# Gate tiles and their dots moved from the scan to the merge gates' fills, and an early phase reordered tile by tile

## The chip, the cores and the metric

The kernel runs as one program on the 8 cores of one Trainium2 chip. Every core computes its own 256 of the 2048 tokens, with no exchange between cores, and reads what it needs of the earlier tokens itself. The time is device microseconds of the slowest core. The profile is that of the slowest core (core 6 of the profiled execution), and the spans of all eight cores are listed too.

## What is computed

One layer with adaptive norm, two attention branches and a gated merge, all float32:

```
mod = silu(c) @ ada_w + ada_b;  shift, scale, gate = split(mod, 3)
h = rms_norm(x, g_norm) * (1 + scale) + shift
qa, ka, va, ga, qb, kb, vb, gb, za, zm = split(h @ w_in)
ya = sliding_window_attention_with_sinks(qa, ka, va) * silu(ga)
log_alpha = log_sigmoid(za @ w_alpha + b_alpha) / 16
yb = rms_norm(gated_linear_attention(qb, kb, vb, log_alpha), g_head) * silu(gb)
merged = sigmoid(zm_a) * (ya @ w_br_a) + sigmoid(zm_b) * (yb @ w_br_b)
out = rms_norm(x + gate * (merged @ w_out), g_final)
```

The modulation needs 24 dot products per partition: for each of 24 tiles of `ada_w` (128 x 1024, 512 KB), every row times silu(c). Tiles 8 to 15 give the scale, 0 to 7 the shift, 16 to 23 the gate. The gate multiplies only the last product, at the very end.

## The kernel before

Everything is written by hand for each engine: five queues of instructions in a fixed order, with semaphores between them. SyncE (SP) issues nearly all DMAs in one queue, in order; a DMA that waits holds back all behind it.

The program has four stages.

- **Early phase.** SP loads the scale tiles (`ada_scale`), blocks of x (`xr_raw`), the key weights (`wkz_raw`) and the shift tiles (`ada_shift`), some in pairs (`ADA_TILES`). VectorE (DVE) makes a dot of each (`dot_c`, L1030, a multiply by the row `c_silu` that sums along the row). `scale_of` and `shift_of` turn the sums into `gscale` and `shift`. TensorE (PE) multiplies the first six blocks by scaled key weights (`keys_plain`, L575) and the shift by the weights (`key_shift`, L612), whose last piece needs the last shift tile. DVE rounds the masks for the decay sums (`later_r`, `upto_r`, `suffix_r`, `all_r`, L1126 to L1132) between two shift groups.
- **Scan.** For pairs of earlier blocks (loop over p, `scan_step`) PE makes keys (`keys`, three products of rounded and rest parts, L547 to L549), the transposed low-rank part (`za_transpose`, L625), decay logits (L634), decay sums (L651 to L659) and outer products (`outer`, L676). Each depends on DVE: `low_rank` (L1143) before the logits, `log_decay` (`la`, L1152, and `la_lo`, L1157) before the sums. ScalarE (ACT) makes the logarithms (L1611 to L1613) and the rounded parts of the columns (`cols_high`, L1551), DVE their rests (`cols_low`, L1072). In steps p = 4, 5, 6 and 8 DVE also makes two of the eight gate dots, between `keys_read` and `log_decay`:

```
                else:
                    j = min(2 * p - 8, 6)
                    gate_sum(j)
                    gate_sum(j + 1)
                log_decay(p - 1, lambda: key_totals(p - 2))
```

The gate tiles lie in six slots of the space of `w_hi`, which the panels of weights take later.
- **Own fills.** The 13 panels of weights come in 52 quarters of 512 KB (`w_raw`, a ring of 8). ACT makes the rounded part of each (`w_high`, L1583) and DVE the rest (`w_low`, L1194), and PE multiplies (`own_fill`). The order is `ORDER`: qa, k, v, qb, ga, vb, s, gb, then eight fills of the merge gates ("zm", panels 5 to 8, quarters 20 to 35), eight of the branch projections ("br", quarters 36 to 43). A quarter's DMA waits until PE has used the quarter 8 before it (`used_up`).
- **End.** The output product, the gate row (`gate_rows`, L693, spread by PE), the residual and the last norm.

The attention's buffers are `v_win`, `probs` and `probsT`; it ends with `attend(3)` (`pv_full`) before the zm fills. `c_silu` lies in `tmp`, which the gates' tanh overwrites.

Of the kernel before, what the change touches and what calls it, by code (L numbers as in the profile page):

```python
# [14 lines left out]
P = 128  # L15
D = 1024
# [3 lines left out]
KB = D // P  # L20
# [22 lines left out]
GATE_SLOT = (0, 1, 2, 3, 0, 1, 4, 5)  # L43
# [13 lines left out]
ADA_TILES = ((0, 1), (2, 3), (4, 5), (6,), (7,))  # L57
# [27 lines left out]
def build(nc, ada_t, x_rows, x_cols, x_own, wkz_in, w_in, w_alpha, sinks, final_g,  # L85
# [57 lines left out]
    gate_tiles = place("gate_tiles", [P, 6, D], at=w_hi_at)  # L143
# [40 lines left out]
    vb = put("vb", [P, TB, 512])  # L184
    final_row = put("final_row", [P, D])

# [53 lines left out]
    small = place("small", [P, 280])  # L240
# [10 lines left out]
    for name, n in TABLES.items():  # L251
# [7 lines left out]
    c_tanh, c_two = cell(KB), cell(KB)  # L259
# [9 lines left out]
    assert used[0] <= 280, used  # L269
# [9 lines left out]
        tanh_c c_two_ready c_full_row c_ready block_turned block_copied wkz_scaled_ready scale_summed shift_summed gate_summed gscale_ready shift_ready wkz_hi_ready wkz_ready kzrow_full kzrow_ready  # L279
# [13 lines left out]
     tanh_c, c_two_ready, c_full_row, c_ready, block_turned, block_copied, wkz_scaled_ready, scale_summed, shift_summed, gate_summed, gscale_ready, shift_ready, wkz_hi_ready, wkz_ready, kzrow_full, kzrow_ready,  # L293
# [116 lines left out]
    with block:  # L410
# [3 lines left out]
        def _(sp):  # L414
# [52 lines left out]
            sp.dma_start(tables[:, TABLES_FIRST:], tables_in[:, TABLES_FIRST:]).then_inc(consts_loaded, 16)  # L467
            rows(4)
            ada(ada_shift, 0, shift_loaded, 1)
            ada(ada_shift, 0, shift_loaded, 2)  # L470
            ada(ada_shift, 0, shift_loaded, 3)
            ada(ada_shift, 0, shift_loaded, 4)
# [13 lines left out]
            for p in range(3, OWN):  # L486
# [5 lines left out]
                for j in (2 * p - 6, 2 * p - 5):  # L492
                    gate(j)
# [48 lines left out]
        def _(pe):  # L542
# [399 lines left out]
            pe.wait_ge(masks_ready, 1)  # L942
# [7 lines left out]
            keys(6, range(4, KB))  # L950
            keys(7, range(2))
# [11 lines left out]
            for p in range(4, PAIRS):  # L963
# [24 lines left out]
                ("zm", 7): [gate_rows],  # L988
# [12 lines left out]
        def _(dve):  # L1001
# [26 lines left out]
            def dot_c(tile, at, done):  # L1028

                V.scalar_tensor_tensor(tile, tile, 0.5, c_silu[:], ALU.mult, ALU.mult, accum_out=mod[:, at:at + 1]).then_inc(done, 1)  # L1030

            def scale_of(i):
# [7 lines left out]
                link(V.tensor_tensor(gscale[:, these], mod[:, 8 + k:8 + k + n], mod_col[:, 8 + k:8 + k + n], ALU.add))  # L1040
                V.scalar_tensor_tensor(gscale[:, these], gscale[:, these], 1.0, norm_col[:, these], ALU.add, ALU.mult).then_inc(gscale_ready, n)
# [49 lines left out]

# [27 lines left out]
            for i in range(len(ADA_TILES)):  # L1119
                key_weights_low(i)  # L1120
# [819 lines left out]
```

## Time and profile before

| | us |
|---|---|
| median of three runs | 338.05 (337.31 to 354.24) |
| profiled execution, its time | 339.12 |
| its span, slowest core (6) | 337.3 |
| spans of the cores | 331.2 to 337.3 |
| PE busy | 312.9 (93%) |
| DVE busy | 214.2 (64%) |
| ACT busy | 172.8 (51%) |
| chain that ended last: PE, DVE, DMA | 69%, 11%, 10% |
| read from HBM | 57.95 MB |

The span lies 1.8 us below the time of the same execution: that is what surrounds the program. A busy share is over the whole span; in the last 200 us PE hardly rests. "Idle before, releaser" in brackets is the time that an engine waited before an instruction, and what ended the wait.

### The profile page before, as it was taken

To read this page: it belongs to the slowest core of one execution; us is meant where nothing else is said; L and a number is where in the kernel's file an instruction comes from. 1 tells how busy PE (TensorE), PEld (TensorE's weight loads), DVE (VectorE), ACT (ScalarE), POOL (GpSimd) and SP (SyncE) were. 2 spreads that over 40 slices of the span, in tenths; PEclk is the share of its full clock that TensorE was granted. 3 is DMA by queue.
4 is the path that set the end of the run, shared out by engine and by line. 5 is a ranking of instruction groups with operands and counts; after the bars stand their busy time and mean duration, and the time that the engine had idled before them with its cause. 6 is when DMAs were issued, how large, how long until landed. Compare 5 with 4: busy or idle time off the path is not lost.

```text
span 337.3 us, 4688 instructions; the slowest of 8 cores (331.2 to 337.3 us)
## 1 busy us (share of the span) xinstructions
PE 312.9 (93%) x1756; PEld 248.9 (74%) x1756; DVE 214.2 (64%) x444; ACT 172.8 (51%) x324; POOL 19.3 (6%) x17
## 2 busy tenths in 40 slices
PE   4968988799969999999999999999999999999992
PEld 4957766755738666777899877887778888888892
DVE  1363985738366879884647498656477446667734
ACT  2457626768335655644552675704544537545323
POOL 0000000000000000000000111100000000234131
PEclk9999999999996999999999999999999999999999
DMA  7999974417984299200163370055364365856003
GB/s 179 320 311 330 331 274 136 180 64 228 275 297 179 67 329 355 111 0 2 30 221 128 123 246 5 0 205 166 131 249 116 142 243 184 319 183 247 4 0 124
DMA packets 16554, 59.30 MB, mean 176 GB/s; under 512 B 1890, under 2 KB 2068, under 8 KB 16404
## 3 DMA queue, kind: packets, MB, share of 16 engines
q1 hardware_dynamic: 15972, 57.44, 50.2%
q10 hardware_dynamic: 560, 1.57, 1.7%
q8 instruction: 14, 0.23, 0.3%
q14 instruction: 8, 0.07, 0.1%
HBM read 57.95 MB, written 1.05 MB: 175 GB/s over the span
## 4 chain that ended last, share of the span: by engine, by line
PE 69%; DVE 11%; DMA 10%; ACT 3%; SPq 3%; issue 2%; DVEq 0%; ACTq 0%
PE bank L547 16%; PE bank L549 16%; PE bank L548 16%; PE bank L676 11%; DMA ada_shift<-in_ada_t 7%; DMA gate_tiles<-in_ada_t 3%; DVE ada_shift L1030 3%; SPq L434 2%; DVE w_lo L1194 1%; PE bank L784 1%; PE bank L658 1%; PE bank L575 1%; DVE wkz_lo L1047 1%; SPq L417 1%; PE bank L651 1%
## 5 line engine op out<-in xcount | busy, mean ns | idle before, releaser
L1194 DVE TENSOR_TENSOR w_lo<-w_raw,w_hi 128x1024 fp32r<-128x1024 f32 x52 | 63.5, 1255 | 28.6 <-ACT w_hi L1583 28.4
L1583 ACT ACTIVATE w_hi<-w_raw 128x1024 fp32r<-128x1024 f32 x52 | 52.5, 1052 | 3.3 <-DMA w_raw<-in_w_panels 3.3
L547 PE MATMUL bank<-w_hi,h_hi 128*128 128x512 f32 x112 | 44.9, 401 | 0.0
L549 PE MATMUL bank<-w_hi,h_lo 128*128 128x512 f32 x112 | 43.8, 391 | 0.0
L548 PE MATMUL bank<-w_lo,h_hi 128*128 128x512 f32 x112 | 43.7, 390 | 0.0
L676 PE MATMUL bank<-xr_raw,kd 128*128 128x512 f32 x64 | 28.8, 592 | 0.0
L547 PEld LDWEIGHTS bank<-w_hi,h_hi 128*128 128x128 f32 x112 | 21.0, 188 | 4.7 <-issue 0.7
L549 PEld LDWEIGHTS bank<-w_hi,h_lo 128*128 128x128 f32 x112 | 21.0, 188 | 4.5
L548 PEld LDWEIGHTS bank<-w_lo,h_hi 128*128 128x128 f32 x112 | 21.1, 188 | 4.0
L676 PEld LDWEIGHTS bank<-xr_raw,kd 128*128 128x128 f32 x64 | 11.6, 190 | 11.6 <-issue 11.5
L547 PE MATMUL bank<-h_hi,w_hi 128*128 128x256 f32 (+1 forms) x64 | 19.2, 300 | 0.0
L549 PE MATMUL bank<-h_hi,w_lo 128*128 128x256 f32 (+1 forms) x64 | 18.5, 289 | 0.0
L548 PE MATMUL bank<-h_lo,w_hi 128*128 128x256 f32 (+1 forms) x64 | 18.5, 289 | 0.0
L547 PE MATMUL bank<-wkz_hi,xt_hi 128*128 128x272 f32 x56 | 17.6, 314 | 0.1
L549 PE MATMUL bank<-wkz_hi,xt_lo 128*128 128x272 f32 x56 | 17.0, 304 | 0.0
L518 POOL TENSOR_TENSOR gt_lo<-gt_plain,gt_hi 128x512 fp32r<-128x512 f32 x4 | 5.1, 1282 | 208.0 <-ACT gt_hi L1723 208.0
L548 PE MATMUL bank<-wkz_lo,xt_hi 128*128 128x272 f32 x56 | 17.0, 304 | 0.0
L1030 DVE SCALAR_TENSOR_TENSOR ada_scale<-ada_scale,c_silu 128x1024 f32<-128x1024 f32 x8 | 9.5, 1221 | 11.7 <-DMA ada_scale<-in_ada_t 7.3
L676 PE MATMUL bank<-xr_raw,kd_odd 128*128 128x512 f32 x32 | 14.4, 592 | 0.0
L575 PE MATMUL bank<-wkz_scaled,xt_raw 128*128 128x272 f32 x48 | 12.0, 397 | 2.3 <-ACT wkz_scaled L1545 2.3
L547 PE MATMUL bank<-w_hi,m_hi 128*128 128x512 f32 (+1 forms) x40 | 14.1, 352 | 0.0
L549 PE MATMUL bank<-w_hi,m_lo 128*128 128x512 f32 (+1 forms) x40 | 13.9, 348 | 0.0
(259 smaller groups left out, 692.7 us busy)
## 6 DMA issues: line engine op xcount, KB each, us to landing
w_raw<-in_w_panels SPq DMA_DIRECT2D x52, 512.0 KB, 4.9
xr_raw<-in_x_rows SPq DMA_DIRECT2D x12, 512.0 KB, 11.6
gate_tiles<-in_ada_t SPq DMA_DIRECT2D x8, 512.0 KB, 9.2
xt_raw<-in_x_cols SPq DMA_DIRECT2D x7, 512.0 KB, 9.6
ada_shift<-in_ada_t SPq DMA_DIRECT2D x3, 1024.0 KB, 17.6
ada_scale<-in_ada_t SPq DMA_DIRECT2D x2, 1024.0 KB, 16.5
xt_raw_more<-in_x_cols SPq DMA_DIRECT2D x3, 512.0 KB, 14.1
h_raw<-in_x_own SPq DMA_DIRECT2D x1, 1280.0 KB, 8.7
```

The lines of the kernel that those rows point to most:

```text
L417: sp.dma_start(dst[:, k:k + n, :], ada_t[8 * group + k:8 * group + k + n].rearrange("j p d -> p j d")).then_inc(loaded[i], 16)
L434: sp.dma_start(rows_of(s), x_rows[s]).then_inc(rows_landed(s)[0], 16)
L518: T(gt_lo[:, 2 * t:2 * t + 2], gt_plain[:, 2 * t:2 * t + 2], gt_hi[:, 2 * t:2 * t + 2].bitcast(F32), ALU.subtract).then_inc(gt_ready, 1)
L547: mm(o, a_hi, b_hi, start=start, stop=False)
L548: mm(o, a_hi, b_lo, start=False, stop=False)
L549: return mm(o, a_lo, b_hi, start=False, stop=stop)
L575: last = mm(key_bank(s)[:, :KZ], xt_early[s][:, k * P:(k + 1) * P], wkz_scaled[:, k, :], start=k == 0, stop=k == KB - 1)
L651: mm(c_acc[:].rearrange("p (i n) -> p i n", i=2), all_r[0:n, :], earlier[:].unsqueeze(1).to_broadcast([n, 2, 256]), start=True, stop=False ...
L676: last = mm(o, kd_of(p)[:, i, a], rows_of(s)[:, b], start=s == 0, stop=s == PREFIX - 1)
L1030: V.scalar_tensor_tensor(tile, tile, 0.5, c_silu[:], ALU.mult, ALU.mult, accum_out=mod[:, at:at + 1]).then_inc(done, 1)
L1194: V.tensor_tensor(w_lo[:, r], w_raw[:, r], w_hi[:, r].bitcast(F32), ALU.subtract).then_inc(w_ready, 1)
L1583: A(w_hi[:, q % RING], w_raw[:, q % RING], ACT.Copy).then_inc(w_hi_ready, 1)
```

## The change

1. The gate tiles lie in four slots over the attention's buffers (`gate_tiles` at `scan_rows_at`). SP issues their DMAs among the quarters 20 to 35 (`GATE_BEHIND`): tiles 0 to 3 once the attention is done (`pv_full`), tile j from 4 on once dot j - 4 is made (`gate_summed`).
2. The eight dots leave the scan and stand one by one in DVE's zm part. They read a copy `c_late` of the silu row, which ACT makes before `tmp` is overwritten; it lies where `final_row` will be, whose load now waits for all dots.
3. `gate_rows` on PE moves behind br fill 1, the copy of its result on ACT behind br fill 2.
4. Scale and shift tiles 2 to 5 are loaded and summed one by one; the second half of `wkz_raw` is issued before scale tiles 4 and 5, shift tile 2 before block 4. `gscale` takes one instruction per tile instead of two per group. On DVE two shift groups stand before the rests of the key weights.
5. The masks leave the shift part and stand behind `cols_low(6)`; PE waits for them later. `cols_high(7)` and `cols_low(7)` stand behind the first decay's chain.

```diff
-GATE_SLOT = (0, 1, 2, 3, 0, 1, 4, 5)
+GATE_SLOTS = 4
+GATE_BEHIND = {20: (0, 1), 22: (2, 3), 28: (4,), 31: (5,), 32: (6,), 35: (7,)}
...
-ADA_TILES = ((0, 1), (2, 3), (4, 5), (6,), (7,))
+ADA_TILES = ((0, 1), (2,), (3,), (4,), (5,), (6,), (7,))
...
+    c_late = place("c_late", [P, D], at=final_at)
+    gate_tiles = place("gate_tiles", [P, GATE_SLOTS, D], at=scan_rows_at)
...
             def gate(j):
...
+                if j < GATE_SLOTS:
+                    sp.wait_ge(pv_full, UNITS)
+                else:
+                    sp.wait_ge(gate_summed, j - GATE_SLOTS + 1)
+                sp.dma_start(gate_tiles[:, j % GATE_SLOTS, :], ada_t[16 + j]).then_inc(gate_loaded[j], 16)
...
-                for j in (2 * p - 6, 2 * p - 5):
-                    gate(j)
...
             for q in range(RING, QUARTERS):
                 quarter(q)
+                for j in GATE_BEHIND.get(q, ()):
+                    gate(j)
                 if q == 4 * P_BR[1] + 3:
                     sp.wait_ge(yT_full, 8)
+                    sp.wait_ge(gate_summed, KB)
...
-            pe.wait_ge(masks_ready, 1)
             za_transpose(0)
...
             keys(6, range(4, KB))
+            pe.wait_ge(masks_ready, 1)
             keys(7, range(2))
...
-                else:
-                    j = min(2 * p - 8, 6)
-                    gate_sum(j)
-                    gate_sum(j + 1)
                 log_decay(p - 1, lambda: key_totals(p - 2))
...
             gate_output(1)
+            gate_sum(0)
             normalise_output()
+            gate_sum(1)
             for n in range(2, 8):
                 splits(("zm", n))
                 if 3 <= n < 7:
                     y_low(n + 1)
+                gate_sum(n)
...
             log_terms(0)
             low_rank_high(1)
+            cols_high(7)
             log_decay_high(0)
...
             own_queries(0)
+            act.wait_ge(shift_summed, KB)
+            A(c_late[:], c_silu[:], ACT.Copy).then_inc(c_kept, 1)
             splits(("qb", 0))
```

SP's queue where the zm quarters are issued. Before, the quarters 20 to 31 stand in three rows of four:

```order
L443 DMA w_raw<-in_w_panels 128x1024 [waits w_used] x3
L443 DMA w_raw<-in_w_panels 128x1024 [waits acc_full]
L443 DMA w_raw<-in_w_panels 128x1024 [waits w_used] x3
L443 DMA w_raw<-in_w_panels 128x1024 [waits acc_full]
L443 DMA w_raw<-in_w_panels 128x1024 [waits w_used] x3
L443 DMA w_raw<-in_w_panels 128x1024 [waits acc_full]
```

Now, from quarter 28 to quarter 35:

```order
L446 DMA w_raw<-in_w_panels 128x1024 [waits w_used]
L453 DMA gate_tiles<-in_ada_t 128x1024 [waits gate_summed]
L446 DMA w_raw<-in_w_panels 128x1024 [waits w_used] x2
L446 DMA w_raw<-in_w_panels 128x1024 [waits acc_full]
L453 DMA gate_tiles<-in_ada_t 128x1024 [waits gate_summed]
L446 DMA w_raw<-in_w_panels 128x1024 [waits w_used]
L453 DMA gate_tiles<-in_ada_t 128x1024 [waits gate_summed]
L446 DMA w_raw<-in_w_panels 128x1024 [waits w_used] x2
L446 DMA w_raw<-in_w_panels 128x1024 [waits acc_full]
L453 DMA gate_tiles<-in_ada_t 128x1024 [waits gate_summed]
```

Gate tiles 4 to 7 stand behind quarters 28, 31, 32 and 35, so quarters 29 to 31 stand behind a wait for the first gate dot, and 33 to 35 behind one for the third.

DVE after the keys of the first blocks, at the start of the scan's first decay. Before:

```order
L1072 TENSOR_TENSOR xt_lo<-xt_raw,xt_hi 128x1024 [waits xt_hi_ready]
L1072 TENSOR_TENSOR xt_lo_more<-xt_raw_more,xt_hi_more 128x1024 [waits xt_hi_ready]
L1143 TENSOR_TENSOR zaT<-bank,zaT 16x256 [waits zaT_hi_ready]
L1152 SCALAR_TENSOR_TENSOR la<-bank,lscr 128x512 [waits log_ready]
L1157 TENSOR_TENSOR la_lo<-la,la_hi 128x512 [waits la_hi_ready]
```

Now (`xt_lo` is block 6, `xt_lo_more` block 7; the rms steps of two blocks stand where the second "..." is):

```order
L1076 TENSOR_TENSOR xt_lo<-xt_raw,xt_hi 128x1024 [waits xt_hi_ready]
L1143 CAST later_r<-tables 128x128
...
L1148 TENSOR_SCALAR all_r<-ones 128x128
L1156 TENSOR_TENSOR zaT<-bank,zaT 16x256 [waits zaT_hi_ready]
L1165 SCALAR_TENSOR_TENSOR la<-bank,lscr 128x512 [waits log_ready]
...
L1170 TENSOR_TENSOR la_lo<-la,la_hi 128x512 [waits la_hi_ready,rs_ready]
L1076 TENSOR_TENSOR xt_lo_more<-xt_raw_more,xt_hi_more 128x1024 [waits xt_hi_ready]
```

The rest of block 7 moved from before the second low-rank part to behind `la_lo`, and the masks came in ahead of that part.

DVE in the zm part, from the normalised output to fill 3. Before:

```order
L1371 TENSOR_TENSOR yb<-yb,small 128x1024 [waits o_gated,dve_step]
L1194 TENSOR_TENSOR w_lo<-w_raw,w_hi 128x1024 [waits w_hi_ready] x4
L1332 SCALAR_TENSOR_TENSOR y_lo<-bank,tables,y_hi 128x256 [waits yT_hi_ready]
```

Now:

```order
L1380 TENSOR_TENSOR yb<-yb,small 128x1024 [waits o_gated,dve_step]
L1033 SCALAR_TENSOR_TENSOR gate_tiles,small<-gate_tiles,c_late 128x1024 [waits gate_loaded1]
L1207 TENSOR_TENSOR w_lo<-w_raw,w_hi 128x1024 [waits w_hi_ready] x3
L1033 SCALAR_TENSOR_TENSOR gate_tiles,small<-gate_tiles,c_late 128x1024 [waits gate_loaded2]
L1207 TENSOR_TENSOR w_lo<-w_raw,w_hi 128x1024 [waits w_hi_ready]
L1341 SCALAR_TENSOR_TENSOR y_lo<-bank,tables,y_hi 128x256 [waits yT_hi_ready]
```

A dot stands before the rests of quarters 28 to 30 and another before that of quarter 31; dot 0 stands ahead of the normalised output.

## Rows read from the trace of the kernel before

**Rows 1.** Spans and mean granted clock of four cores.

```profile
core 0: 334.1 us, clock 0.985
core 1: 331.2 us, clock 0.994
core 2: 336.1 us, clock 0.982
core 6: 337.3 us, clock 0.988
```

**Rows 2.** Timeline, core 6: start, length, instruction, idle before and releaser.

```profile
96.03 1.23 DVE L1030 SCALAR_TENSOR_TENSOR gate_tiles<-gate_tiles,c_silu 128x1024 f32<-128x1024 f32 x1 [3.56 <-DMA gate_tiles<-in_ada_t]
...
100.81 0.79 PE L651 MATMUL bank<-earlier,all_r 33*128 33x512 f32 x1 [2.99 <-DVE la_lo L1157]
...
127.07 0.47 PE L634 MATMUL bank<-w_al,zaT 81*128 81x256 f32 x2 [0.64 <-DVE zaT L1143]
```

**Rows 3.** Core 6, issue to landing of gate tiles 0, 1 (issued 84.8, 85.6).

```profile
DMA to landing us min/median/max: 11.2/11.4/11.7
```

**Rows 4.** Windows, core 6: stretch, busy times, clock (PEclk), DMA share.

```profile
100.00:110.00 10.00, 9.19 (x36) 7.57 (x37) 6.93 (x19) 5.96 (x13) 0.00 (x0) 0.66 0.51 187
```

**Rows 5.** Timeline of PE on core 1, its waits between 80 and 200 us.

```profile
104.86 0.47 PE L634 MATMUL bank<-w_al,zaT 81*128 81x256 f32 x2 [0.41 <-DVE zaT L1143]
112.05 0.49 PE L651 MATMUL bank<-earlier,all_r 33*128 33x512 f32 x1 [0.27 <-DVE la_lo L1157]
120.75 0.47 PE L634 MATMUL bank<-w_al,zaT 81*128 81x256 f32 x2 [0.64 <-DVE zaT L1143]
```

**Rows 6.** Windows of PE alone on core 0: stretch, busy, clock, DMA share.

```profile
60.00:70.00 10.00, 9.80 (x50) 0.83 0.33 129
...
90.00:100.00 10.00, 9.06 (x41) 1.00 0.86 306
100.00:110.00 10.00, 9.60 (x55) 1.00 0.63 212
110.00:120.00 10.00, 9.73 (x52) 1.00 0.65 195
120.00:130.00 10.00, 9.36 (x41) 1.00 0.98 304
```

**Rows 7.** Timeline of DVE, core 6: first shift dot, masks, last shift step.

```profile
33.54 1.23 DVE L1030 SCALAR_TENSOR_TENSOR ada_shift<-ada_shift,c_silu 128x1024 f32<-128x1024 f32 x1 [5.41 <-DMA ada_shift<-in_ada_t]
...
43.26 0.42 DVE L1126 TENSOR_TENSOR w_al<-w_al_raw,w_al_hi 17x256 fp32r<-17x256 f32 x1
...
44.39 1.22 DVE L1030 SCALAR_TENSOR_TENSOR ada_shift<-ada_shift,c_silu 128x1024 f32<-128x1024 f32 x1
...
49.54 0.16 DVE L1056 TENSOR_TENSOR small<-small,tables 128x1 f32<-128x1 f32 x1
```

**Rows 8.** Core 6, issue to landing of shift tiles 6, 7 (issued 26.4, 28.6).

```profile
DMA to landing us min/median/max: 17.9/18.4/18.9
```

**Rows 9.** Timeline, core 6: ACT and PE where the scan begins.

```profile
56.59 1.06 ACT L1551 ACTIVATE xt_hi_more<-xt_raw_more 128x1024 fp32r<-128x1024 f32 x1 [1.15 <-PE bank L575]
...
60.31 0.48 PE L634 MATMUL bank<-w_al,zaT 81*128 81x256 f32 x2 [1.76 <-DVE zaT L1143]
...
62.13 0.29 PE L547 MATMUL bank<-wkz_hi,xt_hi_more 128*128 128x272 f32 x1
```

**Rows 10.** DMA issues of the page: count, KB each, median us to landing.

```profile
w_raw<-in_w_panels SPq DMA_DIRECT2D x52, 512.0 KB, 4.9
```

**Rows 11.** Timeline, core 6: DVE beside fills zm 2, 3; start of zm 4.

```profile
252.19 0.17 DVE L1013 TENSOR_SCALAR small<-small 128x8 f32<-128x8 f32 x1
...
256.78 3.50 DVE L1194 TENSOR_TENSOR w_lo<-w_raw,w_hi 128x1024 fp32r<-128x1024 f32 x3 [1.07 <-ACT w_hi L1583]
262.23 1.23 DVE L1194 TENSOR_TENSOR w_lo<-w_raw,w_hi 128x1024 fp32r<-128x1024 f32 x1 [1.95 <-ACT w_hi L1583]
...
260.59 0.48 PE L547 MATMUL bank<-w_hi,h_hi 128*128 128x512 f32 x1
```

More of the change, by code:

```diff
@@ L239, in build @@
     gates = (product, gate_b[:].rearrange("p (i k) n -> p i (k n)", i=TB))
-    small = place("small", [P, 280])
+    small = place("small", [P, 288])
     assert cursor[0] <= nc.sbuf_usable_end, (cursor[0], nc.sbuf_usable_end)
@@ L933, in _ @@
             keys_plain(3, range(KB))
-            key_shift((0, 1))
+            key_shift((0, 1, 2))
             block_turn(4)
             keys_plain(4, range(KB))
-            key_shift((2, 3, 4, 5))
+            key_shift((3, 4, 5))
             key_shift((6, 7))
@@ L987, in _ @@
                 ("zm", 6): [lambda: y_transpose(7)],
-                ("zm", 7): [gate_rows],
+                ("br", 1): [gate_rows],
                 ("br", 3): [lambda: merged_transpose(0)],
@@ L1090, in gate_sum @@
             def gate_sum(j):
+                if j == 0:
+                    dve.wait_ge(c_kept, 1)
                 dve.wait_ge(gate_loaded[j], 16)
[L1093 removed]
+                dot_c(gate_tiles[:, j % GATE_SLOTS, :], 16 + j, gate_summed, c_late)
             def rms_first():
@@ L1121, in _, with low_rank_weights_low, masks @@
             dve.wait_ge(consts_loaded, 16 * CONSTS)
+            shift_of(2)
             rms_first()
-            shift_of(1)
-            dve.wait_ge(w_al_hi_ready, 1)
-            low = slice(LOW_RANK_AT[2], LOW_RANK_ROWS)
-            V.tensor_tensor(w_al[low, :], w_al_raw[low, :], w_al_hi[low, :].bitcast(F32), ALU.subtract).then_inc(w_al_ready, 1)
-            V.tensor_copy(later_r[:], later)
-            V.tensor_copy(upto_r[:], upto)
-            V.tensor_copy(suffix_r[:], suffix)
-            V.tensor_scalar(sink8, sink8, SINK_SCALE, None, ALU.mult)
-            V.tensor_scalar(half_g, half_g, 0.5, None, ALU.mult)
-            V.tensor_scalar(all_r[:], ones[:], 1.0 / 16.0, None, ALU.mult).then_inc(masks_ready, 1)
-            shift_of(2)
-            shift_of(3)
-            shift_of(4)
+            for i in range(3, len(ADA_TILES)):
+                shift_of(i)
+            def low_rank_weights_low():
+                dve.wait_ge(w_al_hi_ready, 1)
+                low = slice(LOW_RANK_AT[2], LOW_RANK_ROWS)
+                V.tensor_tensor(w_al[low, :], w_al_raw[low, :], w_al_hi[low, :].bitcast(F32), ALU.subtract).then_inc(w_al_ready, 1)
+            def masks():
+                V.tensor_copy(later_r[:], later)
+                V.tensor_copy(upto_r[:], upto)
+                V.tensor_copy(suffix_r[:], suffix)
+                V.tensor_scalar(sink8, sink8, SINK_SCALE, None, ALU.mult)
+                V.tensor_scalar(half_g, half_g, 0.5, None, ALU.mult)
+                V.tensor_scalar(all_r[:], ones[:], 1.0 / 16.0, None, ALU.mult).then_inc(masks_ready, 1)
             def keys_read(s):
@@ L1202, in _ @@
             dve.wait_ge(kzrow_ready, 1)
-            for s in range(4):
-                keys_read(s)
+            keys_read(0)
+            keys_read(1)
+            low_rank_weights_low()
+            keys_read(2)
+            keys_read(3)
             low_rank(0)
             cols_low(6)
+            masks()
+            low_rank(1)
+            log_decay(0, lambda: rms_pair(2))
             cols_low(7)
-            low_rank(1)
-            log_decay(0)
-            rms_pair(2)
             keys_read(4)
@@ L1634, in _ @@
             scaled_key_weights(1)
+            scaled_key_weights(2)
             square(0)
             square(1)
-            for i in range(2, len(ADA_TILES)):
+            for i in range(3, len(ADA_TILES)):
                 scaled_key_weights(i)
```

55 lines of the change are left out of this document (24 added, 31 removed).

## The prediction

> **What bounds the kernel now.** I read the spans of the cores first, because the time is that of the slowest core: core 1 takes 331.2 us and core 6 takes 337.3 on the same work, and the slow cores also show the lower granted clocks [rows 1]. So some 6 us belong to something that hits some cores only. The timeline of core 6 names it. DVE sits idle 3.56 us for a gate tile, then makes two dots, and only then comes to the decay that PE needs: PE waits 2.99 us for `la_lo` [rows 2]. The tiles had taken 11.2 to 11.7 us to land [rows 3]. Right behind this wait the granted clock falls: over 100 to 110 us it is 0.66, a mixture of the levels 2.4 and 1.2 GHz, although PE had been busy before it [rows 4]. At 1 - 0.66 of 10 us that costs another 3.4 us. Core 1 had its tiles in time, and PE there waits only 0.41, 0.27 and 0.64 us, each time for a step of DVE's decay or low-rank chain, in the steps in which DVE has dots in front of it [rows 5]. From 130 us on PE has nothing to wait for but half a microsecond, so what is gained ahead of that moves the end by as much, and what is added behind it must stay hidden.
>
> **The scan without dots.** Each of its steps with dots loses two instructions of 1.23 us on DVE [rows 2] and two transfers. The longest remaining wait of PE behind them is 0.64 us, less than 2.5, so all of them should go, with the wait for the tile. What could be late next is ACT's chain of logarithms, which ends before the dots on every core. Core 6: 2.99 + 3.4 + 0.64 = 7.0 us, from 337.3 to 330.3. Core 1: 1.32, from 331.2 to 329.9. Core 0: its PE rests 0.94 + 0.40 + 0.27 + 0.64 = 2.25 us between 90 and 130 [rows 6], from 334.1 to 331.85. So core 0 becomes the slowest; it has also a fall of the clock at 60 to 70 (0.83, so 1.7 us [rows 6]), which these dots don't cause.
>
> **The early phase.** DVE is busy without a pause from the landing of the first shift tiles at 33.5 to the last step at 49.54 + 0.16 = 49.70, and the last `key_shift` waits for that [rows 7]. The last tile lands at 28.6 + 17.9 = 46.5 [rows 8], so DVE is 1.8 us behind what the DMAs allow (46.5 + 1.22 + 0.16 = 47.9). The change takes `w_al`'s rest and the masks out of this stretch: 44.39 - 43.26 = 1.13 us [rows 7]. Two more additions for the split groups cost about 0.08 each as they overlap, together 0.1 to 0.2. Net 1.0 earlier. The lower bound is 0 (if tiles arrive later in their new order), the upper 1.8.
>
> Then the scan's first decay. ACT no longer rounds block 7 (1.06 us, and 1.15 us of waiting before it) ahead of the logarithms, and PE's wait of 1.76 us for the low-rank part is freed by about that [rows 9]. But block 7's rest is now made behind `la_lo`. Worked through in the new order from rows 9: logarithms end 2.1 earlier, low-rank part at 58.0 instead of 60.2, `la_lo` at 60.7, then 1.2 for the rest of block 7: PE can start on block 7 at 61.9, where it started at 62.13. So the wait moves from in front of the logits to in front of block 7, and only 0.2 is gained there. Behind it the decay's parts are ready sooner, which takes off the small wait for keys 4 and 5 (0.6 us on both cores). I take 0.75 for the whole of this, bounds -0.5 (ACT and DVE meet later than I think) and 1.8 (the full wait). Early phase together 1.8 us.
>
> A rule of the Trainium skill speaks against point 4: "DMA: Bandwidth & Descriptors", Anatomy of one DMA, gives every transfer a fixed cost of about 2.0 us beside its bytes, and its Rules for kernel authors ask for 1 MiB or more per DMA. Four more transfers would cost 8 us by it if nothing overlapped. The trace so far disagrees for a full queue, as the next sentences' row shows.
>
> Tiles 6 and 7 of the shift, both 512 KB, landed at 26.4 + 18.9 = 45.3 and at 46.5, 1.2 us apart [rows 8]. So in a queue that is never empty a single tile costs no more than half a pair, and I cost the splitting at nothing, with the rival below.
>
> **The merge gates' part.** Eight dots of 1.23 us come in where DVE has pauses. Cover: the rests of quarters 28 to 30 started at 256.78 after 1.07 us of idleness, that of 31 at 262.23 after 1.95 [rows 11]. New order on core 6's clock: output step over at 252.2, dot 0 to 253.4, the normalisation (252.2 to 255.7 before) to 257.0, dot 1 to 258.2. SP's gate tile 4 waits for dot 0, so it is issued at 253.5, and quarter 29, queued behind it, at 254.0 instead of 246.0. With the median landing of 4.9 us [rows 10] quarters 29, 30, 31 are in at 258.9, 260.3, 261.8; ACT rounds them to 260, 261.3 and 262.9. DVE's rests: 28 at 259.4, 29 at 261.1, 30 at 262.5, dot 2 to 263.8, 31 at 265.0. Fill zm 4 starts at 260.59 [rows 11] and needs quarter 31 after 18 matmuls at 0.23 us, about 264.8. So this is tight: 0.2 us of wait there, about 1.2 us of room at quarter 35 by the same reckoning. Everything queued behind SP's waits (the quarters, later the final row and residual) still lands before use. I take +0.3, bounds 0 and +1.5. The copy of the silu row costs ACT one 1.06 us instruction (as the one in rows 9); it delays one rest and the first scores in a stretch where ACT idles for over 4 us, so I cost it at nothing. `gate_rows` only changes places in a full PE queue: nothing.
>
> **Sum.** Against the profiled execution (span 337.3, time 339.12, so 1.8 around it): slowest core after = core 0, 331.85 - 1.8 + 0.3 = 330.35, time 332.2, which is 6.9 less. Core 6 would be at 328.8, core 1 at 328.4. The profiled execution was 1.1 above the median of the runs, so I subtract the same 6.9 from 338.05: **331.2 us**. A measurement of this kernel can tell about 2% from no change, so the border of "faster" is 331.3, just at my number.
>
> **Rivals.**
> - *The early gain doesn't come.* The wait in front of block 7 takes the place of the one removed, in full, and tiles land when DVE wants them. For it: the DMAs are at full rate up to 48 us, and I myself find the wait moving. Against: DVE is behind the landings, not ahead. 331.2 + 1.8 = 333.0.
> - *Something else replaces the gate wait in the scan.* Gate tiles land late because the queue holds x blocks; the blocks themselves could be the next to be waited for, or the clock falls again after the early wait on the slowest core. For it: 11 us to land. Against: two transfers of each step disappear, and PE waits for none of the blocks now. 1.7 us for a fall as on core 0 plus as much again in waiting: 334.7.
> - *It is better than the sum.* Core 0's fall of the clock follows the wait at the scan's start; with that wait split, it may go: 1.7 less on the slowest core, 329.5.
> - *Tile by tile is slower.* If a transfer doesn't overlap the next, each of four more costs up to 4.9 - 1.2 = 3.7 us [rows 8, 10]; half of 14.8 puts the last shift step at 46.5 + 7.4 + 1.4 = 55.3 instead of 48.7: 337.8. This is the skill's fixed cost as named above, which by its figure would be 8 us.
> - *The merge part starves PE: slower than before.* Mechanism: SP is held by the wait for dot 0 and again for dot 2, and the quarters behind it land as slowly as the gate tiles did in the scan (11.2 instead of 4.9 [rows 3, 10]). Then quarters 31 and 35 come 6 and 5 us later than reckoned; it decides from 3 us of lateness, since a wait of 2.99 us brought 3.4 us of half clock [rows 2, 4]. Two such places: 2 x 6.4 = 12.8, so 344.0. Against: the share of the DMA engines there is under a half.
>
> **How the numbers follow.** Forecast 0.50, better than the sum 0.15, no early gain 0.18, a new wait in the scan 0.08, tile by tile 0.04, starved 0.05. Of the forecast's own spread (330 to 332.5) 0.6 lies under the border: faster 0.30 + 0.15 = 0.45, slower 0.05, within 2% the rest, 0.50. Range 328.8 to 335.5: it takes in everything but the last two rivals and the ends of the two next to them, some 0.15.
>
> **What would show it.** Right: no wait for `gate_tiles` on any core; PE without a gap from 70 us on, up to the attention; last shift step near 48.7; block 7's keys waiting for their rest at about 60.5; spans of all cores within 2 us. Wrong: a gap of PE in the zm fills with `w_lo` as its releaser; ACT waiting for `w_raw` there; a clock below 1 between 60 and 110 on several cores.

## The result and the profile after

The changed kernel takes 341.48 us (median of four runs, 340.55 to 342.27). The kernel before, on the same chip, takes 337.88 (median of three, 337.31 to 338.05). The ratio of the two is 1.011, interval 1.006 to 1.016: 1.1% slower, where 331.2 us was forecast, and outside the range (328.8 to 335.5). In some executions, whatever the kernel, two or more cores of a die show a granted clock near 0.91 and take some 18 us more, or near 0.82 and some 38 more; they are left out everywhere, and two experiments below, which had no other execution, have no time of the whole kernel and are read on their remaining cores: run 3 on cores 0, 1, 4 and 5, run 11 on all but cores 2 and 3.

The profiled execution took 342.26 us, with a span of 340.5. The cores again, in the form of [rows 1]:

```profile
core 0: 340.5 us, clock 0.980
core 1: 331.9 us, clock 0.998
core 2: 333.5 us, clock 0.996
core 3: 336.0 us, clock 0.995
core 4: 332.3 us, clock 0.995
core 5: 338.1 us, clock 0.990
core 6: 332.6 us, clock 0.996
core 7: 337.5 us, clock 0.989
```

Core 6 did lose what the gate tiles cost it, 337.3 to 332.6. But core 0 stands at 340.5, and three more are over 335. To see where, I took from the traces when PE starts a few instructions that both kernels have, and the time between them. `outer` is the scan's product of keys and values of one block. `key_values(i)` and `read_state(i)` belong to the linear attention of the core's own tokens: the first makes what is added to the state, the second reads the state, and between them DVE updates it. "br" is the first fill of the branch projections. One row is a stretch, one column a core:

```
us                                        core 0     1     2     3     4     5     6     7
before  up to the first outer               67.5  65.5  67.1  65.7  65.7  66.5  66.8  65.4
after                                       65.5  64.4  65.1  65.8  64.3  65.2  64.6  64.5
before  first to last outer (scan)          91.7  90.7  94.2  91.0  90.7  92.3  95.7  91.7
after                                       90.1  90.1  90.1  90.1  90.1  90.1  90.1  90.1
before  key_values(0) to read_state(0)       6.5   6.5   6.5   6.5   6.5   6.5   6.5   6.5
after                                        9.3   6.5   7.3   9.1   7.2   9.3   8.2   8.7
before  from there to read_state(1)'s end   13.4  13.4  13.4  13.4  13.4  13.4  13.4  13.5
after                                       16.3  13.4  13.4  13.4  13.4  15.1  13.4  15.0
before  last outer to the end              174.9 175.1 174.8 174.8 174.8 174.8 174.8 174.9
after                                      184.9 177.4 178.3 180.1 177.9 182.8 177.9 183.0
```

The scan is now the same 90.1 us on every core. The part behind it, which took 174.8 to 175.1 us on each, takes 2.3 to 10.0 more. Most of that is lost at two places.

**Place A**, at the end of the attention. SP's timeline on core 0 (start, from first to last of the row, what it issues, how many):

```profile
214.59 0.33 SPq L446 DMA_DIRECT2D w_raw<-in_w_panels  x1
214.97 0.90 SPq L453 DMA_DIRECT2D gate_tiles<-in_ada_t  x2
215.92 1.92 SPq L446 DMA_DIRECT2D w_raw<-in_w_panels  x2
218.23 0.94 SPq L453 DMA_DIRECT2D gate_tiles<-in_ada_t  x2
219.22 10.05 SPq L446 DMA_DIRECT2D w_raw<-in_w_panels  x5
```

Quarters 20 to 23 with gate tiles 0 to 3 between them. The quarters' landing in this stretch, least, median and most:

```profile
DMA to landing us min/median/max: 5.0/10.3/13.4
```

ACT, DVE and PE behind it, core 0:

```profile
226.00 1.06 ACT L1595 ACTIVATE w_hi<-w_raw 128x1024 fp32r<-128x1024 f32 x1 [2.02 <-DMA w_raw<-in_w_panels]
228.03 1.06 ACT L1595 ACTIVATE w_hi<-w_raw 128x1024 fp32r<-128x1024 f32 x1 [0.97 <-DMA w_raw<-in_w_panels]
...
232.65 1.06 ACT L1595 ACTIVATE w_hi<-w_raw 128x1024 fp32r<-128x1024 f32 x1 [2.80 <-DMA w_raw<-in_w_panels]
```

```profile
229.12 1.23 DVE L1207 TENSOR_TENSOR w_lo<-w_raw,w_hi 128x1024 fp32r<-128x1024 f32 x1 [0.81 <-ACT w_hi L1595]
...
230.60 1.24 DVE L1359 SCALAR_TENSOR_TENSOR state<-state,small,bank 128x128 f32<-128x128 f32 x4
```

```profile
231.89 1.15 PE L863 MATMUL bank<-state,qbT 64*64 64x128 f32 x16 [2.77 <-DVE state L1359]
```

PE waits 2.77 us for the linear attention's state, and no quarter is late for its own fill. The state update L1359 has everything it needs, but stands on DVE behind the rests of quarters 21 and 22, which stand behind ACT's rounding, which stands behind the landings. Then the clock falls. The windows of core 0 (stretch, busy times of PE, weight load, DVE, ACT and POOL, granted clock, DMA share, GB/s):

```profile
220.00:230.00 10.00, 9.12 (x55) 7.08 (x53) 4.01 (x4) 4.42 (x6) 0.00 (x0) 1.00 1.01 304
230.00:240.00 10.00, 8.11 (x36) 6.37 (x37) 4.71 (x11) 2.36 (x10) 0.00 (x0) 0.66 0.72 248
```

The DMA share is 1.01 in the first: the engines have no time left. 0.66 is a mixture of the two levels, 2.4 and 1.2 GHz, as in [rows 4]: 3.4 of the 10 us would be lost by it if PE had never rested in them, and the table shows 2.9. So this place costs core 0 2.8 and 2.9 us (third and fourth pair of rows in the table), core 1 nothing, and the others 0.7 to 4.5.

**Place B**, beside fills zm 2 to 6. SP on core 0, then ACT and PE:

```profile
252.40 0.33 SPq L453 DMA_DIRECT2D gate_tiles<-in_ada_t  x1
252.77 1.38 SPq L446 DMA_DIRECT2D w_raw<-in_w_panels  x3
...
262.34 0.33 SPq L453 DMA_DIRECT2D gate_tiles<-in_ada_t  x1
262.71 1.82 SPq L446 DMA_DIRECT2D w_raw<-in_w_panels  x3
```

```profile
269.51 1.06 ACT L1595 ACTIVATE w_hi<-w_raw 128x1024 fp32r<-128x1024 f32 x1 [2.04 <-DMA w_raw<-in_w_panels]
274.11 1.06 ACT L1595 ACTIVATE w_hi<-w_raw 128x1024 fp32r<-128x1024 f32 x1 [3.54 <-DMA w_raw<-in_w_panels]
```

```profile
276.48 0.50 PE L550 MATMUL bank<-w_hi,h_hi 128*128 128x512 f32 x1 [2.54 <-DVE w_lo L1207]
279.15 0.50 PE L550 MATMUL bank<-w_hi,h_hi 128*128 128x512 f32 x1 [1.00 <-DVE w_lo L1207]
```

SP stands at gate tile 4 until dot 0 is done at 252.37, with quarters 29 to 31 behind it, and at tile 6 until dot 2 is done at 262.31, with 33 to 35. Quarters 29 to 31 still land after 4.8 to 6.4 us. Quarters 33, 34 and 35 take 6.8, 10.9 and 11.5, 33 and 34 are rounded late, and PE waits 2.54 and 1.00, together 3.54 us. Behind the second wait stands a gate dot. ACT has rounded quarter 35 at 276.96, but DVE is at a dot then, and takes up the rest of the quarter behind it:

```profile
276.74 1.21 DVE L1033 SCALAR_TENSOR_TENSOR gate_tiles<-gate_tiles,c_late 128x1024 f32<-128x1024 f32 x1
...
277.88 1.22 DVE L1207 TENSOR_TENSOR w_lo<-w_raw,w_hi 128x1024 fp32r<-128x1024 f32 x1
```

So where a quarter is late, a dot can add up to 0.9 us here. The groups of the page of core 0, with [rows 10] for the landing before (4.9):

```profile
L1595 ACT ACTIVATE w_hi<-w_raw 128x1024 fp32r<-128x1024 f32 x52 | 53.2, 1054 | 20.0 <-DMA w_raw<-in_w_panels 20.0
...
w_raw<-in_w_panels SPq DMA_DIRECT2D x52, 512.0 KB, 6.8
```

### The profile page after: what moved, and what is told of

Its sections match the earlier page's. It is cut to its first block, busy times and chain, and to the rows that moved or that the text cites. A ratio compares the mean times of both kernels' runs of the same rounds, so it can differ in the third digit from the quotient of the medians.

```text
span 340.5 us, 4692 instructions; the slowest of 8 cores (331.9 to 340.5 us)
## 1 busy us (share of the span) xinstructions
PE 315.6 (93%) x1756; PEld 249.8 (73%) x1756; DVE 215.2 (63%) x445; ACT 174.2 (51%) x325; POOL 19.3 (6%) x17
## 4 chain that ended last, share of the span: by engine, by line
PE 62%; DMA 12%; DVE 12%; SPq 7%; ACT 4%; issue 2%; DVEq 0%
PE bank L550 14%; PE bank L552 13%; PE bank L551 13%; PE bank L679 13%; DMA w_raw<-in_w_panels 8%; DMA ada_shift<-in_ada_t 4%; DVE w_lo L1207 2%; DVE ada_shift L1033 2%; SPq L420 2%; ACT w_hi L1595 2%; PE bank L787 1%; PE bank L661 1%; SPq L437 1%; DVE gate_tiles L1033 1%; SPq L467 1%
## 5 line engine op out<-in xcount | busy, mean ns | idle before, releaser
L1595 ACT ACTIVATE w_hi<-w_raw 128x1024 fp32r<-128x1024 f32 x52 | 53.2, 1054 | 20.0 <-DMA w_raw<-in_w_panels 20.0
L550 PE MATMUL bank<-w_hi,h_hi 128*128 128x512 f32 x112 | 46.3, 413 | 3.5 <-DVE w_lo L1207 3.5
L551 PE MATMUL bank<-w_lo,h_hi 128*128 128x512 f32 x112 | 44.7, 399 | 0.0
L552 PE MATMUL bank<-w_hi,h_lo 128*128 128x512 f32 x112 | 44.6, 399 | 0.0
L550 PEld LDWEIGHTS bank<-w_hi,h_hi 128*128 128x128 f32 x112 | 21.7, 194 | 9.7 <-DVE w_lo L1207 4.7
L679 PEld LDWEIGHTS bank<-xr_raw,kd 128*128 128x128 f32 x64 | 11.6, 190 | 11.6 <-issue 11.5
L550 PE MATMUL bank<-wkz_hi,xt_hi 128*128 128x272 f32 x56 | 16.6, 297 | 0.1
L552 PE MATMUL bank<-wkz_hi,xt_lo 128*128 128x272 f32 x56 | 16.2, 289 | 0.0
L551 PE MATMUL bank<-wkz_lo,xt_hi 128*128 128x272 f32 x56 | 16.1, 288 | 0.0
L578 PE MATMUL bank<-wkz_scaled,xt_raw 128*128 128x272 f32 x48 | 13.2, 420 | 1.7 <-ACT wkz_scaled L1560 1.7
L679 PE MATMUL bank<-xr_raw,kd_odd 128*128 128x512 f32 x32 | 14.4, 592 | 0.0
L529 POOL TENSOR_TENSOR tmp<-tmp,tmp 128x512 f32<-128x512 f32 x4 | 8.6, 2151 | 98.7 <-DVE tmp L1397 98.7
## 6 DMA issues: line engine op xcount, KB each, us to landing
ada_scale<-in_ada_t SPq DMA_DIRECT2D x6, 512.0 KB, 17.1
```

The source lines that it names most:

```text
L529: T(tmp[:, g % 2, :], tmp[:, g % 2, :], tmp2[:], ALU.add).then_inc(m_plain, 1)
L550: mm(o, a_hi, b_hi, start=start, stop=False)
L551: mm(o, a_hi, b_lo, start=False, stop=False)
L552: return mm(o, a_lo, b_hi, start=False, stop=stop)
L578: last = mm(key_bank(s)[:, :KZ], xt_early[s][:, k * P:(k + 1) * P], wkz_scaled[:, k, :], start=k == 0, stop=k == KB - 1)
L679: last = mm(o, kd_of(p)[:, i, a], rows_of(s)[:, b], start=s == 0, stop=s == PREFIX - 1)
```

## Experiments

**The theory.** The gate tiles' transfers pile up with quarters that the in-order engines must round next, and all that stands behind these roundings is late. **Rivals:** SP's waits for dots hold the quarters; the eight dots hold DVE; the early phase is at fault. There are twelve runs. They were made on several chips, and a ratio is to the kernel before in the same set.

### 1 and 2: both places' transfers later, and thin transfers

```
-GATE_BEHIND = {20: (0, 1), 22: (2, 3), 28: (4,), 31: (5,), 32: (6,), 35: (7,)}
+GATE_BEHIND = {27: (0, 1, 2, 3), 31: (4, 5), 35: (6, 7)}
```

> Gate tiles 0 to 3 are loaded behind quarter 27 and 4 to 7 behind quarters 31 and 35 (two each); dots, buffers and everything else as in the changed kernel. Pile-up (the gate tiles' transfers, four at a time ahead of quarters whose rounding the in-order engines need next, make those land late): the stretch from the last outer product to the end goes from 177 to 185 us back to 175 to 176 on every core, the clock falls at 231 us go, the time is 332.5 to 333.5, some 8.5 under the changed kernel. Dots (the eight dots themselves push DVE's rests back): no change, 341. Held queue (SP stands at its waits for dots): these waits go here too, so it expects the same as the pile-up; the thin tiles tell them apart.

```
-sp.dma_start(gate_tiles[:, j % GATE_SLOTS, :], ada_t[16 + j])
+sp.dma_start(gate_tiles[:, j % GATE_SLOTS, :64], ada_t[16 + j][:, :64])
...
```

Left out of this cut: how the dots read the 64 columns fifteen times over, and a wait of DVE for `pv_full` ahead of the first dot.

> The gate tiles' transfers carry 64 of 1024 columns (a sixteenth of the bytes), at the places of the changed kernel and with its waits on SP; the dots read the 64 columns over and over (960 elements instead of 1024). It leaves out most of the gate's weights. Pile-up: the quarters land as before, 332 to 334. Held queue or the dots themselves: 339 to 342, as in the changed kernel.

With both moved: 333.8 and 335.55 us, a little above the 332.5 to 333.5 expected. The ratio to the kernel before (337.45 and 339.41) is 0.989 with an interval of 0.972 to 1.006, so by itself it doesn't show this version to be faster than the kernel before. From the last outer product to the end it takes 175.0 to 175.4 us on all cores, against 174.8 to 175.1 before the change. The dots are the same eight of 1.22 us at the same places of DVE's order, so where no quarter is late they cost nothing. The slowest core of the 335.55 is core 5 (333.7; the others have 329.8 to 331.4), and it lost its time in the early phase: from the last `key_shift` to the first outer product it takes 18.4 us, the others 15.7, at a granted clock of 0.55 from 50 to 55 us and of 0.77 for the next 5. What brought this about was not looked into. Core 0 at place A, for comparison with the rows above: SP, the landing of quarters 20 to 23, DVE with the state, and the window in which the gate tiles land:

```profile
213.83 14.67 SPq L446 DMA_DIRECT2D w_raw<-in_w_panels  x8
228.54 2.06 SPq L453 DMA_DIRECT2D gate_tiles<-in_ada_t  x4
```

```profile
DMA to landing us min/median/max: 3.8/5.5/7.3
```

```profile
223.25 3.50 DVE L1207 TENSOR_TENSOR w_lo<-w_raw,w_hi 128x1024 fp32r<-128x1024 f32 x3 [0.26 <-ACT w_hi L1595]
226.66 0.42 DVE L1341 SCALAR_TENSOR_TENSOR y_lo<-bank,y_hi 128x256 fp32r<-128x256 f32 x1
227.00 1.24 DVE L1359 SCALAR_TENSOR_TENSOR state<-state,small,bank 128x128 f32<-128x128 f32 x4
```

```profile
230.00:240.00 10.00, 10.00 (x59) 8.03 (x58) 5.71 (x8) 4.74 (x13) 0.00 (x0) 1.00 0.98 294
```

Landing 5.5 instead of 10.3, PE without a pause, the clock 1.00. The DMA engines are as full (0.98), only ten microseconds later, when nobody needs the next quarter before 235 us.

The thin transfers keep every wait of SP and nearly all of DVE's work. Place A is cured on all cores (6.5 or 6.6 us, 13.4 or 13.5). So there it is the bytes. At place B five cores are cured and cores 1, 3 and 2 lose 0.5, 1.4 and 5.8 us; the kernel takes 337.6 (one execution), between the 332 to 334 expected for the bytes and the 339 to 342 for the waits. Core 2 there, SP, ACT and PE:

```profile
246.43 1.38 SPq L446 DMA_DIRECT2D w_raw<-in_w_panels  x3
```

```profile
251.89 1.06 ACT L1601 ACTIVATE w_hi<-w_raw 128x1024 fp32r<-128x1024 f32 x1 [2.46 <-DMA w_raw<-in_w_panels]
255.69 1.06 ACT L1601 ACTIVATE w_hi<-w_raw 128x1024 fp32r<-128x1024 f32 x1 [2.74 <-DMA w_raw<-in_w_panels]
```

```profile
258.06 0.50 PE L550 MATMUL bank<-w_hi,h_hi 128*128 128x512 f32 x1 [1.80 <-DVE w_lo L1213]
260.27 0.79 PE L550 MATMUL bank<-w_hi,h_hi 128*128 128x512 f32 x1 [0.53 <-DVE w_lo L1213]
...
260.00:270.00 10.00, 9.73 (x31) 7.75 (x32) 6.65 (x10) 3.79 (x5) 0.00 (x0) 0.68 0.73 228
```

Of the 5.8, 2.3 us are waiting and about 3.2 the lower clock (the last row, 1 - 0.68 of 10 us). This core rested less than core 0 did in all at place B of the changed kernel, where the clock kept 1.00, and paid more.

So the theory covers place A alone. At place B the held queue can cost time without the tiles' bytes. The bytes have a part in it too: with them, in run 5 below, all eight cores lose 1.2 to 5.0 us there, and without them three.

### 3 and 4: each half of the change alone

Early only: hunks of the early phase kept, gate tiles and dots back in the scan. Gates only: the reverse.

> The early phase of the changed kernel (tile by tile, masks and low-rank rest moved), the gate tiles and dots still in the scan as before. The first outer product begins some 1.1 us earlier, the rest is as before: 336.5 to 337.5, if the scan's gate waits don't take it back. If the early part were at fault for the slowing: over 340.

> The early phase as before, the gate tiles and dots moved as in the changed kernel. If the two parts simply add: the changed kernel plus 1.1 us, 342 to 343. If the early part causes any of the slowing: under 341.

Gates only takes 342.66 us, with 175.6 to 182.5 us from the last outer product to the end: all of the loss, and in this one execution 1.2 us more than the changed kernel. Early only: cores 0, 1, 4 and 5 have spans of 333.4, 330.5, 330.1 and 333.3, and 174.8 to 175.3 us behind the scan. The early part is not at fault.

### 5 and 6: one place each

```
GATE_BEHIND = {27: (0, 1, 2, 3), 28: (4,), 31: (5,), 32: (6,), 35: (7,)}   # first later
GATE_BEHIND = {20: (0, 1), 22: (2, 3), 31: (4, 5), 35: (6, 7)}             # last later
```

> Only gate tiles 0 to 3 go behind quarter 27; tiles 4 to 7 stay at the changed kernel's places (behind quarters 28, 31, 32, 35). Pile-up theory: the first place is cured on every core (6.5 us from the first key value product to the first read of the state, 13.4 from there to the second's end, no clock fall at 231 us), the second stays (the stretch from the second read of the state to the first merge fill is 34 to 38 us on its 8 cores, 34.0 when cured). 335 to 337.5.

> Only gate tiles 4 to 7 go behind quarters 31 and 35; tiles 0 to 3 stay behind quarters 20 and 22. Pile-up theory: the first place stays (6.5 to 9.3 us to the first read of the state, half clock for 3 to 7 us on some cores), the second is cured: 34.0 us from the second read of the state to the first merge fill on all cores. 336.5 to 339.5. If the waits of SP alone were the cause, this would be as fast as with both moved, 333.5.

### 10 and 11: place B, the wait ahead of 29 or the one ahead of 33

```
GATE_BEHIND = {27: (0, 1, 2, 3), 28: (4,), 31: (5,), 35: (6, 7)}   # wait ahead of 29
GATE_BEHIND = {27: (0, 1, 2, 3), 31: (4, 5), 32: (6,), 35: (7,)}   # wait ahead of 33
```

> Both places moved but for one transfer: gate tile 4 stays behind quarter 28, so that SP stands at its wait for dot 0 with quarters 29 to 31 queued behind it (issued at 246 to 247 us instead of 238 to 241). If this wait is what the second place costs: the stretch from the second read of the state to the first merge fill is 34.5 to 39 us on some cores (it was 35.4 to 39.0 with both waits); if the wait for dot 2 is, 34.0 on all.

> The counterpart: gate tile 6 stays behind quarter 32, with quarters 33 to 35 queued behind SP's wait for dot 2 (issued at 257 instead of 251 us), tiles 4 and 5 behind quarter 31. If this is the wait that costs: 34.5 to 39 us on some cores in the same stretch; if the one for dot 0 is, 34.0 on all. If the two together make it, each alone gives under 1 us.

Both keep SP's wait for dot 1 ahead of quarter 32, and run 11 the one for dot 0 too; these two also stand there in run 1, where nothing is lost. The same stretches from these traces; nothing is lost at 6.5, 13.4 and 34.0:

```
us                                              core 0     1     2     3     4     5     6     7
5   A: key_values(0) to read_state(0)              6.5   6.5   6.5   6.5   6.5   6.5   6.5   6.5
6                                                  9.1   6.5   8.5   6.5   9.1   6.8   8.4   6.5
5   A: from there to read_state(1)'s end          13.4  13.4  13.4  13.4  13.5  13.4  13.4  13.4
6                                                 15.0  13.4  15.1  13.4  16.4  13.4  13.4  13.4
changed kernel  B: from there to first br         38.2  36.4  36.4  36.6  36.2  37.3  35.3  38.2
5               B                                 35.6  39.0  37.2  35.6  36.9  36.3  38.6  35.2
6               B                                 34.0  34.0  34.0  34.0  34.0  34.0  34.0  34.0
10              B, wait for dot 0 ahead of 29     36.2  34.2  34.2  35.7  36.6  34.0  36.8  36.6
11              B, wait for dot 2 ahead of 33     35.2  34.0     -     -  36.0  34.0  34.0  34.5
```

Each place is cured on all cores by moving its own transfers, and not by moving the other's: 336.36 us with the first moved (one execution), 335.95 to 337.5 with the last (ratio to the kernel before 0.998, interval 0.994 to 1.002). At place B the wait for dot 0 ahead of quarter 29 costs up to 2.8 us without the one ahead of 33 (334.3 to 338.1 us in all, ratio 0.997, 0.992 to 1.001). The one for dot 2 ahead of quarter 33 costs up to 2.0 without the other. Both in one run reach 5.0. So neither reading, one wait or the two only together, holds: each costs by itself. Each of these edits moves a tile's bytes together with its wait; what of the 2.8 and 2.0 is the bytes' was not separated. Why a core loses much in one run and nothing in another stays open: the landings differ from core to core, and what of that is the other seven cores' traffic was not tried.

### 7, 8, 9 and 12: the early phase's own losses

The first outer product came earlier, but two of the steps I had counted gave nothing. In the changed kernel, core 1:

```profile
35.60 1.22 DVE L1033 SCALAR_TENSOR_TENSOR ada_shift<-ada_shift,c_silu 128x1024 f32<-128x1024 f32 x1 [0.62 <-DMA ada_shift<-in_ada_t]
```

```profile
60.37 0.36 PE L550 MATMUL bank<-wkz_hi,xt_hi_more 128*128 128x272 f32 x1 [1.48 <-DVE xt_lo_more L1076]
```

Run 7 makes block 7's rest before `la_lo`. Run 8 puts shift tile 2's dot behind the key weights, without that. Run 9 has both, and run 12 repeats it.

```
-            log_decay(0, lambda: rms_pair(2))          # 7, 9
-            cols_low(7)
+            log_decay(0, lambda: cols_low(7))
+            rms_pair(2)
-            shift_of(1)                                # 8, 9
             for i in range(len(ADA_TILES)):
                 key_weights_low(i)
+            shift_of(1)
-            za_transpose(2)                            # 9
-            keys(7, range(2, KB))
+            keys(7, range(2, 5))
+            za_transpose(2)
+            keys(7, range(5, KB))
```

> As the kernel with both places moved (gate tiles 0 to 3 behind quarter 27, 4 to 7 behind 31 and 35), and in the early phase DVE makes the rest of block 7 between la and its rest la_lo instead of behind it, with the norm's small steps of pair 2 behind both. PE's wait of 1.5 us for that rest before block 7 should shrink to 0.1 to 0.4, since it is there at 59.3 instead of 60.6 us, and the wait for la_lo that follows stays at nothing (needed at 60.1, ready at 59.9). First outer product 1.0 to 1.2 earlier than with both places moved alone, cores at 328.6 to 330.3, time 332 to 332.8. If la_lo becomes late instead: no change, 333.8.

> As the kernel with both places moved, and shift tile 2's dot goes behind the eight rests of the key weights instead of ahead of them (with it, the key_shift calls of PE are those of the kernel before). Theory: in the changed kernel DVE stands 0.6 to 1.3 us for tile 2 there, which gives back what taking the masks out had won, so the last shift step comes at the same time as before. Now DVE has no pause between the first shift dot and the last step, which comes 0.6 to 1.3 us earlier relative to the first dot: from the first dot's start to the last key_shift 16.1 to 16.7 us instead of 17.1 to 17.8; whole kernel 332.5 to 333.2. Rival: the last tile's landing is the bound, and nothing moves.

> All that the experiments point to: both places moved, block 7's rest ahead of la_lo, shift tile 2 behind the key weights, and za_transpose(2) behind the fifth of block 7's eight matmul groups instead of the second, so that PE has 1.1 us of work while DVE makes kz of block 5 (it waited 0.8 us for that with block 7's rest first). First outer product 0.8 us earlier for each of the last two: 331 to 331.8 in all, and all cores within 2 us. If something else is late behind each: as with block 7's rest first alone, 332.3.

> The fastest version once more, for its ratio to the kernel before: 330.5, ratio 0.98.

Run 9 also gives PE three of block 7's products ahead of `za_transpose(2)`, and in runs 8 and 9 the third `key_shift` piece moves behind block 4's keys. All four have both places moved as in run 1.

Run 7 took 331.82 to 332.74 us, ratio 0.985 (0.982 to 0.989). The time fits, the reason doesn't: from the last `key_shift` to the first outer product it takes 15.4 us against 15.7, 0.3 gained and not 1.1. PE's wait moved on, as seen on core 2:

```profile
58.23 0.36 PE L550 MATMUL bank<-wkz_hi,xt_hi_more 128*128 128x272 f32 x1 [0.16 <-DVE xt_lo_more L1076]
...
60.75 0.39 PE L628 MATMUL bank<-tables,kz_own 128*16 128x128 f32 x2 [0.85 <-DVE kz_own L1152]
```

Run 8 took 332.03 us (one execution), under the 332.5 to 333.2 expected. From the first shift dot to the last `key_shift` it takes 15.7 us on all eight cores. In run 1 that was 15.7 on five cores, and 16.7 to 17.0 on the three on which tile 2 was late. So the wait costs up to 1.3 us there, by core; over all the runs with this order the longest is 2.66 (core 7 of run 7). The mending takes away what there was of it. My expected figures for this stretch, 16.1 to 16.7 instead of 17.1 to 17.8, were 0.4 to 1.4 too long on both sides.

Run 9 took 330.36 and 330.60 us, less than the 331 to 331.8 expected, and run 12 330.47. On both chips the kernel before took 336.0 to 338.4 in the same sets (medians 336.3 and 337.2): 0.983 and 0.980, worked out from these few executions, without an interval. The last `key_shift` to the first outer product is 14.4 us on all cores, and PE shows no wait between 57 and 63 us on core 2. The cores' spans are 325.8 to 328.7. This is the fastest version.

## Why the prediction was wrong

**The step that failed** is the merge gates' part, taken at +0.3 us with bounds of 0 and 1.5. In the profiled execution it was 10.0 on core 0 and 2.3 on core 1, which lost least. Core 0 went from 334.1 to 340.5: 2.0 earlier at the first outer product (1.8 forecast), 1.6 less in the scan (2.25), 10.0 more behind it (0.3). Two of the prediction's own signs of being wrong came: a gap of PE in the zm fills with `w_lo` as its releaser, and ACT waiting for `w_raw` there.

- I costed gate tiles 0 to 3 at nothing without saying so: I followed only tile 4 and what comes behind it. Four transfers of 512 KB ahead of quarters 21 to 23 brought the landings from 5.5 to 10.3 us (run 1 against the changed kernel), and the instruction that was late was none of the fills, but a state update that shares DVE with the rests. I had asked what else is queued behind a wait for SP's waits alone, and it had to be asked for ACT's wait for `w_raw` too.
- At place B I found the mechanism and used the wrong number. I took the median landing over all 52 quarters, 4.9 us [rows 10], for three quarters issued at once with two gate tiles. In the changed kernel that was about right on core 0 for quarters 29 to 31 (4.8 to 6.4) and wrong for the next three (6.8 to 11.5); the upper end is what the gate tiles of the scan had shown, 11.2 to 11.7 [rows 3]. The rival that "starves PE", at a chance of 0.05, named this mechanism and priced two places of it at 6.4 us each, both at SP's waits for dots. That part came true at place B, at 4.2 us on core 0. Place A, 5.7 us, is none of its two places: that its 344.0 is nearer to the measured 341.48 than the forecast is in part luck. My ground against it, a DMA share under a half, was read from the kernel before, and the change puts eight more transfers there. On core 0 it was 0.44 and 0.45 between 250 and 270 us, and is 0.63 and 0.91 now.
- The last outer product to `key_values(0)` takes 67.0 against 66.8, 0.2 us more; forecast 0. The copy to `c_late` lies in this stretch, but that it is the cause was not tested, and on some cores of later runs that have the copy too (core 5 of run 10) it takes 66.8. `gate_rows` was free: first br to the end grew by the 1.7 us by which the stretch ahead of it shrank.

**The scan** was right in the main. Core 6 gained 5.6 us (95.7 to 90.1) where I had 7.0, core 1 gained 0.6 (1.32) and core 0 1.6 (2.25). The wait of 0.64 us, which I laid to dots [rows 2, 5], is still there, and its releaser too:

```profile
119.06 0.47 PE L637 MATMUL bank<-w_al,zaT 81*128 81x256 f32 x2 [0.64 <-DVE zaT L1156]
```

```profile
115.61 1.48 DVE L1085 SCALAR_TENSOR_TENSOR h_raw<-h_raw,small,rs_row 128x320 f32<-128x320 f32 x3
117.00 1.47 DVE L1091 SCALAR_TENSOR_TENSOR h_lo<-h_raw,small,h_hi 128x320 fp32r<-128x320 f32 x3
118.50 0.41 DVE L1156 TENSOR_TENSOR zaT<-bank,zaT 16x256 fp32r<-16x256 f32 x1
```

In that step it is the core's own tokens that stand ahead on DVE, not a dot. 0.64 was in the sum of all three cores, and it explains cores 0 and 1 to 0.1 us. On core 6 another 0.8 is left. Its 3.4 us for the half clock took PE as never resting in that window, in which it was busy for 9.19 of 10 us; the rest I did not follow. No clock falls between 60 and 130 us on core 0 now, so the fall that I thought independent of the dots (0.83 in [rows 6]) went too:

```profile
60.00:70.00 10.00, 8.56 (x46) 6.37 (x46) 6.64 (x17) 5.71 (x12) 0.00 (x0) 1.00 0.30 123
```

**The early phase** was forecast at 1.8 (1.0 and 0.75). By the first two rows of the table the mean over cores of the first outer product is 66.3 before and 64.9 after, 1.3 earlier (66.27 to 64.93). The shift chain gave nothing: its last step comes at the same mean time. Relative to its first dot it ended about 0.4 earlier, as the wait for tile 2 (0.62 above) took the place of the masks; the first dot itself came 0.5 later in this execution, which is within what it varies by (means of 32.2 to 33.7 over the runs). The scan's first decay gave 1.0 us on five cores and 1.8 on three, more than the 0.75; there I had foreseen that PE would wait for block 7's rest.

**Tile by tile is slower** was not borne out as the 6.6 us that the rival priced. Single tiles in a full queue cost DVE a wait of at most 2.66 us for one that was asked for too early, on most cores none or under 1.3, and none in run 8. The Trainium skill, "DMA: Bandwidth & Descriptors", Anatomy of one DMA, gives its fixed cost of about 2.0 us for DMAs that GpSimd issues, and the ones here are SyncE's. By that figure four more are an estimated 8 us if nothing overlaps; no stretch of the early phase shows that. What more transfers did cost, at place A, they cost by bytes, since the thin ones, equal in number, cost nothing there.

**What the forecast would have been worth.** I had forecast 6.9 us less than the kernel before. With the tiles issued where no quarter is needed soon, run 1 gave 333.8 and 335.55 beside 337.45 and 339.41 of the kernel before. With the early order mended as well it was 330.4 to 330.6, 5.8 and 6.7 us under the medians of their sets. So most of the gain that I had summed up can be had; it needed the tiles' other place in SP's order and three mends of the early phase that were not in the change.

## What to carry over

When a load is moved, read the landing times in the stretch that it goes to, by the worst and not by the median of the page, and ask of each transfer that it delays which in-order engines wait for that one and what else stands behind them. Here the late instruction was not a user of the data, but a neighbour on DVE. A wait on the queue that issues the loads belongs behind those that are needed next: the same transfers and waits behind quarters 27, 31 and 35 instead of 20, 22, 28 and 32 were worth 6 to 8 us (run 1 against the changed kernel, on different chips). And a gain on one engine's chain should be followed one wait further, since twice here PE's wait only moved to the next step.

## Of the hardware

- Twelve transfers of 512 KB issued in 15 us made the first four quarters among them land after 5.0 to 13.4 us, at a DMA share of 1.01 and 304 GB/s over ten microseconds. With the gate tiles behind, these four landed after 3.8 to 7.3.
- Even with only a sixteenth of the gate tiles' bytes, three quarters issued within 1.4 us of each other after a wait could take over 8 us: quarter 30 on core 2 of the thin run was issued at 246.9, and ACT waited for it until 255.69. Why is open.
- Whether the clock falls after a rest is not settled by its length. Core 3 of the changed kernel rested 2.50 us at the same place as core 0 and kept full clock (1.00 from 225 to 245 us); core 4 of run 6 rested 2.51 us and fell to a mean of 0.66:

```profile
231.94 0.69 PE L863 MATMUL bank<-state,qbT 64*64 64x128 f32 x16 [2.50 <-DVE state L1359]
...
225.00:235.00 10.00, 7.50 (x48) 5.92 (x47) 6.32 (x11) 5.14 (x14) 0.00 (x0) 1.00 0.99 312
```

```profile
231.24 1.15 PE L863 MATMUL bank<-state,qbT 64*64 64x128 f32 x16 [2.51 <-DVE state L1359]
...
230.00:240.00 10.00, 8.76 (x39) 6.84 (x40) 4.05 (x10) 2.36 (x10) 0.00 (x0) 0.66 0.63 235
```
